# A hybrid trunk layer on one Trainium2 core: the first 128 tokens go through the experts by gathered rows instead of dense products

**Trace summary.** How to read it: one execution, slowest core, us unless ns; L and a number is a source line. 1 busy time by engine, 2 the same in 40 slices (tenths; PEclk the granted TensorE clock), 3 DMA queues, 4 the chain that set the end, 5 groups by cost and what they waited for, 6 DMA issues and landing times. The chain is left out here.

```text
span 4925.7 us, 76001 instructions
## 1 busy us (share of the span) xinstructions
PE 4621.5 (94%) x26535; PEld 4267.9 (87%) x26535; DVE 2934.6 (60%) x7187; ACT 1213.9 (25%) x2193; POOL 520.1 (11%) x346
## 2 busy tenths in 40 slices
PE   5998998788989999999989999999999989999997
PEld 4897898668989999999988989899999978888885
DVE  3632344461179998999974444444444456666666
ACT  4542222241112222333332212121212111111111
POOL 0201344220000000000000000000000012222221
PEclk7999999899999999999999999999999999999998
DMA  4111111222133222566662212121111133333333
GB/s 143 35 53 64 46 61 61 82 101 88 48 111 106 99 100 96 153 174 176 181 173 99 71 62 71 62 71 62 68 65 63 58 111 138 138 138 138 138 139 132
DMA packets 459993, 489.69 MB, mean 99 GB/s; under 512 B 311584, under 2 KB 381472, under 8 KB 458272
## 3 DMA queue, kind: packets, MB, share of 16 engines
q1 hardware_dynamic: 453184, 459.12, 28.6%
q0 software_dynamic: 6624, 28.32, 1.5%
HBM read 340.84 MB, written 146.54 MB: 99 GB/s over the span
## 5 line engine op out<-in xcount | busy, mean ns | idle before, releaser
L2192 DVE TENSOR_TENSOR peer_y<-peer_y,stored_pv 128x512 f32<-128x512 f32 x648 | 443.0, 686 | 270.3 <-PE stored_pv L2219 269.3
L2217 PE MATMUL stored_pv<-stored_Vh,stored_Ch 128*128 128x512 f32 x1296 | 505.3, 390 | 17.0 <-DVE stored_Cl L2178 17.0
L2218 PE MATMUL stored_pv<-stored_Vl,stored_Ch 128*128 128x512 f32 x1296 | 505.1, 390 | 0.0
L2219 PE MATMUL stored_pv<-stored_Vh,stored_Cl 128*128 128x512 f32 x1296 | 505.1, 390 | 0.0
L2399 DVE TENSOR_TENSOR peer_y<-peer_y,experts_pv 128x512 f32<-128x512 f32 x504 | 339.4, 686 | 265.9 <-PE experts_pv L2439 265.9
L2422 PE MATMUL experts_pu<-peer_xh,experts_Uh 128*128 128x384 f32 x1344 | 449.9, 335 | 28.7 <-DVE experts_Ul L2362 28.7
L2153 POOL TENSOR_TENSOR stored_C<-stored_C,stored_G 128x1152 f32<-128x1152 f32 x72 | 192.7, 2676 | 2686.8 <-DMA stored_G<-gates 2686.8
L2424 PE MATMUL experts_pu<-peer_xh,experts_Ul 128*128 128x384 f32 x1344 | 449.8, 335 | 0.0
L2423 PE MATMUL experts_pu<-peer_xl,experts_Uh 128*128 128x384 f32 x1344 | 449.7, 335 | 0.0
L2024 DVE TENSOR_SCALAR gates_scaled<-gates_iota,retrieve_slotT 128x128 f32<-128x128 f32 x1152 | 397.9, 345 | 4.8 <-issue 4.8
L2437 PE MATMUL experts_pv<-experts_Vh,experts_Ch 128*128 128x512 f32 x1008 | 392.2, 389 | 2.3 <-DVE experts_Cl L2362 2.3
(11 more groups left out here) (339 smaller groups left out, 9524.3 us busy)
## 6 DMA issues: line engine op xcount, KB each, us to landing
gates<-gates_G SPq DMA_DIRECT2D x72, 1024.0 KB, 11.2
stored_C<-acts SPq DMA_DIRECT2D x72, 576.0 KB, 3.8
stored_G<-gates SPq DMA_DIRECT2D x72, 576.0 KB, 4.8
stored_Vr<-in_peer_v SPq DMA_DIRECT2D x72, 512.0 KB, 6.4
experts_G<-gates SPq DMA_DIRECT2D x56, 576.0 KB, 3.7
experts_Ur<-in_peer_u SPq DMA_DIRECT2D x56, 512.0 KB, 5.4
experts_Vr<-in_peer_v SPq DMA_DIRECT2D x56, 512.0 KB, 5.8
acts<-topk_act SPq DMA_DIRECT2D x135, 192.0 KB, 1.9
```

What stands on the lines that cost most here:

```text
L2192: nc.vector.tensor_tensor(dst, dst, pv[r % RING][:], ALU.add).then_inc(y_added, 1)
L2217: mm(pv[r % RING][:], Ch[p][j][:, t], Vh[p][j][:, cols], start=(j == 0), stop=False)
L2218: mm(pv[r % RING][:], Ch[p][j][:, t], Vl[p][j][:, cols], start=False, stop=False)
L2219: last = mm(pv[r % RING][:], Cl[p][j][:, t], Vh[p][j][:, cols], start=False, stop=(j == 1))
```

**Starting point.**

- median of 3 runs: 4929.74 us
- the profiled execution, its own time: 4927.47 us
- its span in the profile: 4925.7 us
- TensorE busy: 4621.5 us (94%), 26535 records
- VectorE busy: 2934.6 us (60%)
- ScalarE busy: 1213.9 us (25%)
- GpSimd busy: 520.1 us (11%)
- mean granted TensorE clock: 0.972
- DMA: 489.69 MB, 99 GB/s over the span

**Reference program.**

```python
q = (xb @ wq).reshape(T, PEER_HEADS, 2, PEER_DKEY // 2)
s = jnp.einsum('thpk,hpnk->thpn', q, keys)
...                                        # two top-16, then top-16 of their sums: i1, i2, cv
e = (i1 * PEER_NKEYS + i2).reshape(T, 128) # 8 heads x 16 = 128 experts of 128*128 for each token
gate = softmax(cv).reshape(T, 128)
act = gelu(einsum('ted,td->te', u_tab[e], xb))
return einsum('te,ted->td', gate * act, v_tab[e])
```

**Patch.** It is made of these parts (`TD` = 1024 tokens are tiles 1 to 8, `TU` = 512):
- **Products.** All U products run over the tokens 128 to 1151 alone, in two chunks of 512 columns (`NTU` = 2): 2 x 8 x 3 = 48 matmuls with 512 columns a block. V products have 16 accumulators instead of 18: 48 matmuls a block. `gates` and `acts` in DRAM have rows of 1024 floats instead of 1152.
- **Gates.** The gate loop runs over 8 tiles. The three blocks of the ninth turn come behind the loop, alone. VectorE writes `idx` (the experts' row numbers, uint32) and `gate0` from `slotT` of tile 0.
- **Rows of h.** `stage_back` keeps tile 0 as `h0`; `stage_queries` turns it with 8 transposes, ScalarE copies it out of PSUM in two pieces, and SP stores it to DRAM (`rows`).
- **U side.** In `stage_experts` GpSimd fetches for token n the 128 rows of U that `idx` names, by one indirect DMA (512 KB, two buffers), SP loads the token's row of h to all 128 partitions (512 KB, two buffers), and VectorE multiplies and sums them in one instruction with `accum_out`. There are 5 such dot products in each of the steps 0 to 25, at five places of VectorE's step.
- **V side.** In `stage_stored`, in each of the steps 0 to 31, GpSimd fetches the V rows of 4 tokens (4 indirect DMAs of 512 KB, 4 such groups in the ring) after its two gate products. VectorE makes for each of them a [128, 32] matrix with the coefficients in one column, and TensorE adds 8 float32 matmuls [128 x 32] x [128 x 512] to two more PSUM banks, each into one strip of 32 columns of the array (`tile_position`), after the 8th accumulator of the step. ScalarE copies the two banks to tile 0 of `y` at the end.
- **Buffers.** Six PSUM banks in the V ring of both stages. In `stage_stored` the split operands lie in the space of `xh` and `xl`.

The core of the diff:

```diff
@@ Ahead.products
-        cols = slice(c * TC, (c + 1) * TC)
+        cols = slice(P + c * TU, P + (c + 1) * TU)
@@ stage_back, ScalarE
+                    if t - 2 == 0:
+                        nc.scalar.activation(h0[:], h[:], ACT.Copy).then_inc(first_kept, 1)
@@ stage_queries, SP, ScalarE and TensorE
+                    sp.wait_ge(rows_made, 2)
+                    sp.dma_start(dram["rows"], rows[:].rearrange("p a b -> p (a b)")).then_inc(rows_out, 16)
...
+            for i in range(2):
+                act.wait_ge(rows_turned, i + 1)
+                nc.scalar.activation(rows[:, i, :], ps[i][:], ACT.Copy).then_inc(rows_made, 1)
...
+            for k in range(KB):
+                last = nc.tensor.transpose(ps[k // GH][:, k % GH * P:(k % GH + 1) * P], h0[:, k, :], core.ident[:])
@@ stage_gates
-            with dve.Fori(0, TILES) as t:
+            nc.vector.scalar_tensor_tensor(out=idx[:], in0=core.slotT[:, 1, 0:P], scalar=float(P), in1=core.slotT[:, 2, 0:P],
+                                           op0=ALU.mult, op1=ALU.add).then_inc(picked, 1)
+            with dve.Fori(0, DENSE) as t:
...
+            for j in range(A):
+                ahead.low(dve, DENSE * A + j, j)
...
+            for j in range(A):
+                for c in range(NTU):
+                    ahead.products(pe, DENSE * A + j, j, c)
@@ stage_gates, SP
+            with sp.Fori(0, DENSE) as t:
+                tile(t)
+            ahead.load(sp, DENSE * A + 2)
+            for j in range(A):
+                ahead.store(sp, DENSE * A + j)
@@ stage_stored, GpSimd
+            def rows(g):
+                if g >= VRING:
+                    pool.wait_ge(acc_made, g - VRING + 1)
+                for j in range(STRIPS):
+                    pool.indirect_dma_start(buffer(g, j), None, dram["peer_v"].rearrange("a b d -> (a b) d"),
+                                            bass.IndirectOffsetOnAxis(idx[:, j * STRIP + g:j * STRIP + g + 1], 0))\
+                        .then_inc(vg_in[g % VRING], 16)
...
+            for s in range(PAIRS):
+                gate(s, s % 2)
+                if s < GROUPS_G:
+                    rows(s)
@@ stage_stored, VectorE (behind the add r == 4)
+                for j in range(STRIPS):
+                    last = nc.vector.tensor_scalar(only[p][:, j, :], iota[:], iota[:, bass.ds(g, 1)],
+                                                   coef[:, bass.ds(g + j * STRIP, 1)], ALU.is_equal, ALU.mult)
@@ stage_stored, TensorE (behind the accumulator r == 7)
+                pe.wait_ge(only_made, s + 1)
+                pe.wait_ge(vg_in[slot], 16 * s + (16 * STRIPS - 16 * slot))
+                for half in range(2):
+                    for j in range(STRIPS):
+                        strip = slice(j * STRIP, (j + 1) * STRIP)
+                        last = mm(acc[half][strip, :], only[p][:, j, :], buffer(slot, j)[:, half * YC:(half + 1) * YC],
+                                  start=is_(s, 0), stop=is_(s, GROUPS_G - 1), tile_position=(0, j * STRIP),
+                                  skip_group_check=True)
@@ stage_experts, SP's step (behind the two V and the two U loads)
+                load(2 * s + 4, 0, "g")
+                for q in range(PER):
+                    if is_(s, -1) or (isinstance(s, int) and s * PER + q + 2 >= P):
+                        continue
+                    sp.wait_ge(dotted, s * PER + (q + 1))
+                    load_row(s * PER + (q + 2), (parity + q) % 2)
+                load(2 * s + 5, 1, "g")
@@ stage_experts, GpSimd
+            for n in range(P):
+                if n >= 2:
+                    pool.wait_ge(dotted, n - 1)
+                pool.indirect_dma_start(ug[n % 2], None, dram["peer_u_rows"], bass.IndirectOffsetOnAxis(idx[:, n:n + 1], 0))\
+                    .then_inc(ug_in[n % 2], 16)
@@ stage_experts, VectorE: dot 0 first in the step, dots 1 to 3 behind the adds r = 3, 8, 13, dot 4 behind the two V lows
+                dve.wait_ge(ug_in[i], 8 * n + (16 - 8 * i))
+                dve.wait_ge(row_in[i], 8 * n + (16 - 8 * i))
+                nc.vector.scalar_tensor_tensor(out=ug[i], in0=ug[i], scalar=1.0, in1=row[i][:], op0=ALU.mult, op1=ALU.mult,
+                                               accum_out=dots[:, bass.ds(n, 1)]).then_inc(dotted, 1)
@@ build
-    dram["gates"] = nc.dram_tensor("gates", (P, P, T), F32).ap()
-    dram["acts"] = nc.dram_tensor("acts", (P, P, T), F32).ap()
+    dram["gates"] = nc.dram_tensor("gates", (P, P, TD), F32).ap()
+    dram["acts"] = nc.dram_tensor("acts", (P, P, TD), F32).ap()
```

More of the change, by code:

```diff
@@ L2082, in tile @@
                 ahead.store(sp, t * A + 1)
-                if not last:
-                    ahead.load(sp, t * A + 4)
+                ahead.load(sp, t * A + 4)
                 ahead.store(sp, t * A + 2)
@@ new lines, in stage_stored @@
+        Vr, C, G = two("Vr", [P, D], F32), two("C", [P, TD], F32), two("G", [P, TD], F32)
+        Vh, Vl = four(xh, 0), four(xl, 0)
+        Ch, Cl = four(xh, 4), four(xl, 4)
+        rows_of = [st.sb(f"rows{i}", [P, STRIPS, D]) for i in range(VRING)]
+        pv = [st.psum(f"pv{i}", [P, YC]) for i in range(RING)]
+        acc = [st.psum(f"acc{i}", [P, YC]) for i in range(2)]
+        iota = st.sb("iota", [P, STRIP])
+        coef = st.sb("coef", [P, P])
+        only = [st.sb(f"only{i}", [P, STRIPS, STRIP]) for i in range(2)]
```

290 lines of the change are left out of this document (185 added, 105 removed).

**Outcome.** The edit saved 5.3% of the run time.

The changed kernel takes 4670.41 us (median of 4 runs, 4665.56 to 4672.89); the kernel before took 4929.6 beside it. The ratio is 0.9472, 95% interval 0.9456 to 0.9489: 5.3% faster. The forecast was 4620 us in a range of 4585 to 4785, so the sign and the range hold, and 50 us of the forecast gain of 308.5 are missing. The profiled execution of the changed kernel has its own time of 4672.89 us and a span of 4671.2.

What follows compares the result with a forecast made beforehand. TensorE was taken as the bound, with VectorE close behind in topk and gates. The terms -34 - 74 - 168 - 34 + 1.5 = -308.5 us from 4927.5 gave 4620 us, range 4585 to 4785 (the forecast's own 4585 to 4680).

Steps and rivals of the forecast that it cites:

- What bounds the kernel: TensorE bounds all expert stages; its savings count fully in experts and stored, in topk and gates only what VectorE leaves.
- Up to topk: Small additions (a ScalarE copy in stage_back, transposes and copies in queries, two VectorE passes): +1.5 us, bounds 0 and 4.
- Topk: Topk stage: VectorE's tile of 60.5 us becomes the bound, and the tail gains 5.8 us; together -34 us.
- those 27.9 us go: Topk: VectorE's waits for high parts of U caused by late TensorE, 27.9 us, disappear.
- Gates: Gates stage: 8 tiles at 62.4 us, loop 501 us, then 50 us to experts; 551 against 624.7, -74 us.
- the late third block: Gates tail: the third block's load waits behind four gate stores; 28 us with the two splits, TensorE ending near 39.
- Experts: Experts stage: 1222 us against 1390.1, -168 us, with the added dots, gathers and row loads at cost 0.
- rival 2: Experts: gathers land late; 20 us turnaround adds 250 us (4870), 17 us adds 57 (4677); chance 11%.
- Stored: Stored stage: dense part 786 us, -98; strips 32 x 2.0 = +64; GpSimd's added work costs 0; in all -34 us.
- Rival 3: Stored: GpSimd becomes the bound; 6 us a gather gives 4780; 6% between 4.8 and 7.2 us, 5% above.
- Rival 1: Stored: strips run one after another, 7.0 us a step, 160 us more, 4780 us; chance 8%.
- Rival 4: Gates: gate stores slow down with pieces 4096 bytes apart; twice as dear is +200 us, 4820; chance 4%.

Runs made afterwards that it cites:

- t_order: Changed kernel with SyncE in topk asking for U of block n + 2 ahead of the store of block n: 4650.29 us, topk 561.7 against 570.7.
- g_pool: Changed kernel with the last four gate stores issued by GpSimd's queue, not SyncE's: 4658.31 us, gates 548.0 against 556.4.
- dense_only: Changed kernel without the whole path of the first 128 tokens behind gates (gathers, dots, strips): 4573.46 us, stored 786.5 against 881.6.
- s_onestrip: Changed kernel without 7 of the 8 strip matmuls in steps 1 to 30 of stored: 4631.82 us, stored 843.3 against 881.6.
- the version with the three small edits: Changed kernel with stored's second coefficient split behind add 11, topk's U load ahead of the store, last gate stores on GpSimd's queue: 4621.42 us, ratio 0.9378.
- s_low11: Changed kernel with VectorE's second coefficient split in stored behind add 11 instead of 13: 4641.86 us, stored 853.9 against 881.6.

**Why the prediction was right or wrong.**

**What bounds the kernel** held. TensorE's columns paid in full in experts and stored, and in topk and gates only up to VectorE.

**Up to topk**, +1.5, bounds 0 and 4: measured -0.1. As this part varies by 5.6 us between kernels that don't touch it, the term can't be told from nothing.

**Topk**, -34: measured -18.4. The step that failed is "those 27.9 us go". It took TensorE's extra slack as enough, and didn't follow what SyncE's queue hangs on: the load of U behind the store of the activations, behind the GELU, behind TensorE. From first to last split the stage gained 15.1 us (560.1 to 545.0); with either link gone 24.1 and 24.3. The other 3.6 of the 27.9 stayed, for a cause that no run here shows, and the tail gained 3.3 us and not 5.8. The tile bound of 60.5 us was right for a VectorE without waits: in t_order the restarts of TensorE at 1543.57 and 1603.86 are 60.3 us apart.

**Gates**, -74: measured -68.3. The forecast's loop ends with the last U matmul of the loop, 2.8 us behind the last gate product at 2457.0. Up to there it is 506.9 us against 501 forecast, mainly since a tile takes 63.0 us where 62.4 was taken, and this is the term that was mis-sized. From there to experts it is 49.5 against 50. In that the late third block was right (restart 27.6 us behind the loop, 28 forecast), and two errors cancelled: the block took 12.6 us instead of 10.9, at a granted clock of 0.50 in its first 3.5 us, and the way from its last matmul to experts 9.3 instead of 11. The wait need not have been accepted: g_pool shows the queue as the cause.

**Experts**, -168: measured -165.4 with the gap behind the stage. The paces (28 x 192 x 0.2273) and "cost 0" for 128 dots, gathers and row loads are both shown by dense_only, 1242.2 against 1241.9 us. A gathered U landed in about 5.5 us (10.2 at most), the row of h in 4.3, against the 12 us of cover. A dot product took 1.22 us, under both of the values that it was weighed between. So rival 2 fell. The traffic forecast of 192 GB/s is the 192 of the row above.

**Stored**, -34: measured -2.1, and this is the largest miss. Both terms that the step counted are right: 786 for the dense part (786.5), 2.0 us for the strips (2.11, +67.4 in place of +64), and the reading that four strips run together is shown by s_onestrip: one strip alone costs 1.18 us, eight 2.06, so the second round of four adds 0.88, what a full float32 matmul of 512 columns takes by the prediction's 4 x 0.222. The step that failed is the one that cost the added work of GpSimd at nothing, since it was 11 of 23.8 us. It read GpSimd as a sum of busy time. What it does to VectorE beside it stood in the prediction's own figures: the dot product was weighed between 1.28 us and 2.00, "the one that ran beside a GpSimd product". That row was used to price a new operation, and not asked of the old ones. Nor is 2.00 a time that any of its operations took: it is the mean of nine, five of 1.28 us and four of 2.90, and the four are those beside GpSimd's sum of two SBUF operands:

```profile
4899.29 2.34 POOL L2534 TENSOR_TENSOR peer_y<-peer_y,final_x 128x1024 f32<-128x1024 f32 x1 [56.03 <-DVE peer_y L2519]
4899.81 2.90 DVE L2519 SCALAR_TENSOR_TENSOR peer_y<-peer_y,final_root,final_gate 128x1024 f32<-128x1024 f32 x1
```

Here too the operation ends 1.08 us after GpSimd's. In the stored stage before, 7 of the 36 second splits met a product, and TensorE waited for none of them between steps. The gathers moved the product onto the split that ends the step, 27.7 us. Two of the prediction's own signs came true, a step of stored over 23.8 us and VectorE's instructions longer in that stage, the second beside the products and not beside the gathers. Rival 3, GpSimd as the bound, names the right engine and another mechanism: at 1.2 us a gather it was nowhere near 4.8.

**Rival 1** fell: strips of 32 columns run together like those of 2. **Rival 4** fell: the gate stores land 11.3 us after issue, before 11.2. An indirect DMA held GpSimd 0.94 us for 128 rows. The Trainium skill's about 102 cycles for each gather index ("GPSIMD Engine Reference", section Performance pitfalls for Q7 kernels) is not what an indirect DMA pays here.

**The number.** 4620 is close to what the parts are worth when nothing collides: the version with the three small edits takes 4621. Against the forecast its profiled execution has -6 us up to topk (1377.6 where 1383.8 was forecast), +5 in topk, -2 in gates, +1 in experts and +4 in stored. That these cancel to 1 is luck in part: the -6 is within the spread of that part, and the gates of the forecast held a wait that this version no longer has. That the changed kernel itself falls into the forecast's own range, 4585 to 4680, is luck too: its upper end was set for dots that cost a few us a step and a gate tile of 64 us. Neither came, and the collision that took the room was not in the sum.

**What to carry to other kernels.**

When work goes to an idle engine, don't only add up its busy time: look at which operations it will now run beside, and above all whether one of them is the last before a handover. A late operation costs nothing two places earlier; moving it is the cheapest repair. When one engine is relieved, follow each wait of the next one through the queues that issue transfers: a load that stands behind a store inherits whatever the store waits for, and moving only the load may just change the name of the wait.

**What the runs showed of the hardware.**

- GpSimd's product of two SBUF operands (1024 columns, 2.40 us) stops a VectorE operation with two SBUF operands that starts behind it: 0.39 and 1.13 us into a product, the subtraction of 1.22 us ended 1.07 and 1.08 us after it. The other way round the subtraction keeps its 1.22 us and the product ends 2.26 us after it, up to 3.41 us long in s_low11.
- A gather that GpSimd starts while such a subtraction runs is held up as well. 48 of the 128 gathers of the stored stage took 1.10 to 1.95 us, all of them begun during a split, and ended 0.81 to 0.85 us after it; the others took at most 1.02. Two of one step:

```profile
4108.15 1.85 POOL L2214 DMA_INDIRECT stored_rows<-in_peer_v,peer_idx  x1 [0.16 <-issue]
4110.31 0.94 POOL L2214 DMA_INDIRECT stored_rows<-in_peer_v,peer_idx  x1 [0.30 <-issue]
```

  (The split of V beside the first ran from 4107.94 to 4109.17.)
- Indirect DMAs of 128 rows of 4 KB are cheap here: 0.94 us of GpSimd, landed 5.4 to 5.5 us after issue in the median, as plain loads of the same size in these stages (3.7 to 6.8).
- Eight strip matmuls of 32 weight columns and 512 moving columns, two for each of the four strips, cost TensorE 2.06 us in the trace with the change to strips and back (2.11 by the stage's time), one alone 1.18. The stage's plain matmuls, in fp32r, take 0.2273 each.
- Open: why TensorE came back from an idle time of 2.27 us at a lower granted clock in one tile and at the full one in the next (0.83 and 1.00 over 10 us of t_order). Also open: the matmuls of topk have a median of 393 ns, those of the other stages 389, as before the change (337 and 334); nothing was tried on that.
